# Twelve converted experts instead of 21, chunked activations, and six experts loaded while the gate is computed

## The diff under test

`HT`, `qT` and `mT` are laid out by chunks of 512 tokens, so that the place of a chunk is free once it has been used, and the expert buffers (10, not 11) and the tiles of the expert stage are put into those places. Twenty experts are loaded directly and twelve converted; six of the direct ones (slots 0 to 5) are loaded during the front. The last three converted experts loaded ahead (slots 9, 6, 7) wait for their own places and not for the second gather. The stream of `x` rows has six buffers, not seven.

```diff
-NPC = 21
+NPC = 12
-        HT = rg(O_HT, 8 * 2304).rearrange("p (k n) -> p k n", k=8)
+        HTc = rg(O_HT, 4 * 4096).rearrange("p (c k n) -> p c k n", c=4, k=8)
+        HTx = rg(O_HT + 32768, 8 * 256).rearrange("p (k n) -> p k n", k=8)
+        def HT(k, t0, n):
+            if t0 >= L:
+                return HTx[:, k, t0 - L:t0 - L + n]
+            return HTc[:, t0 // 512, k, t0 % 512:t0 % 512 + n]
...
-        DIRECT = (0, 1, 11, 13, 16, 18, 21, 23, 25, 28, 30)
+        DIRECT = (0, 1, 2, 3, 4, 5, 10, 12, 13, 15, 16, 18, 20, 21, 23, 24, 26, 28, 29, 31)
...
-        O_XW = [O_WS + 16384, O_WS + 20480, O_KV, O_KV + 4096, O_KV + 8192, O_PB + 4096, O_PB + 8192]
+        O_XW = [O_WS + 16384, O_WS + 20480, O_PB + 8192, O_PB + 4096, O_QO, O_QO + 4096]
...
+        DX_AT = {17: 2, 25: 3, 27: 4, 35: 5}
...
-                if i in (6, 10, 13, 16, 20, 25):
+                if i in (12, 21):
                     yield "pc", i
+                if i in DX_AT:
+                    yield "dx", DX_AT[i]
...
-        O_WX = [O_E, 40960, 61440, O_MD + 4096, 73728, 86016, 98304, 110592, 122880, 135168, 147456]
+        O_WX = [O_E, O_KV, O_HT, O_HT + 12288, O_MT, O_MT + 12288, O_HT + 24576, O_WS, O_MD + 4096, O_PB]
...
                 elif what == "early":
                     e.wait_ge(p_gb, 2 * NGU)
-                    for p in (2, 3):
+                    for p in (8,):
...
+            def direct(p):
+                r0 = expert_of(p) * 128
+                e.dma_start(out=wx[p], in_=wmoe_d[r0:r0 + 128, :]).then_inc(d_wx[p], 16)
...
-            e.wait_ge(p_rp, 4)
-            precast(1)
             e.wait_ge(p_rp, 7)
             win_load(2, W_CX1)
             m2_load(0)
-            precast(1)
             e.wait_ge(p_rp, 12)
-            precast(1)
-            e.wait_ge(p_rp, 16)
             precast(1)
...
-                if i in (1, 4, 7, 10, 13, 17, 20, 23, 26, 29):
+                if i in (1, 4, 7, 10, 13, 17, 20, 23):
                     precast(1)
             e.wait_ge(p_yl, 32)
             win_load(1, W_GB1)
+            e.wait_ge(p_pv, 32)
+            direct(1)
             for what, arg in behind_gate():
...
+                elif what == "dx":
+                    if arg == 2:
+                        e.wait_ge(p_gb, 32)
+                    elif arg == 3:
+                        e.wait_ge(p_gb, 48)
+                    elif arg == 4:
+                        e.wait_ge(p_wo, 16)
+                    else:
+                        e.wait_ge(p_wo, 24)
+                    direct(arg)
...
                     m2_load(6)
                     m2_load(7)
-                    r0 = expert_of(1) * 128
-                    e.dma_start(out=wx[1], in_=wmoe_d[r0:r0 + 128, :]).then_inc(d_wx[1], 16)
+                elif what == "row" and arg == 15:
+                    e.wait_ge(p_wo, 32)
                     for i in range(NG):
                         for h in range(2):
                             e.memset(xg[i][h], 0.0).then_inc(g_z, 1)
...
-            e.wait_ge(d_xg[1], 32)
-            e.wait_ge(v_pos, 2 * NQ)
             e.wait_ge(p_lg, 16)
             for i in range(NH):
                 e.wait_ge(d_hr[i], 64)
-            for p in range(4, NB):
-                converted(p)
+            converted(9)
+            e.wait_ge(p_md, md_m2(7))
+            converted(6)
+            converted(7)
```

More of the change, by code:

```diff
@@ L66, in build_program @@
         O_LG = O_E + 12288
-        HT = rg(O_HT, 8 * 2304).rearrange("p (k n) -> p k n", k=8)
+        HTc = rg(O_HT, 4 * 4096).rearrange("p (c k n) -> p c k n", c=4, k=8)
[4 more added lines that the diff above has]
+            return HTc[:, t0 // 512, k, t0 % 512:t0 % 512 + n]
         WSr = [rg(O_WS + i * 8192, 4096) for i in range(3)] + [rg(O_W3, 4096)]
-        qT = rg(O_QO, 8192).rearrange("p (j n) -> p j n", j=4)
+        qT = rg(O_QO, 8192).rearrange("p (c j n) -> p c j n", c=4, j=4)
         ucv = rg(O_UC, 8200).rearrange("p (j n) -> p j n", j=4)
@@ L72, in build_program @@
         wof = rg(O_UC, 8192).rearrange("p (k n) -> p k n", k=8)
-        mT = rg(O_MT, 16384).rearrange("p (k n) -> p k n", k=8)
+        mT = rg(O_MT, 16384).rearrange("p (c k n) -> p c k n", c=4, k=8)
         cvf = rg(O_MT, 8192, F32).rearrange("p (j n) -> p j n", j=4)
@@ L120, in build_program @@
         d_pc = [sem("d_pc%d" % i) for i in range(8)]
-        d_xw = [sem("d_xw%d" % i) for i in range(7)]
+        d_xw = [sem("d_xw%d" % i) for i in range(6)]
         d_hr = [sem("d_hr%d" % i) for i in range(4)]
-        d_wx = [sem("d_wx%d" % i) for i in range(11)]
-        d_wb = [sem("d_wb%d" % i) for i in range(11)]
+        d_wx = [sem("d_wx%d" % i) for i in range(10)]
+        d_wb = [sem("d_wb%d" % i) for i in range(10)]
         d_xg = [sem("d_xg%d" % i) for i in range(3)]
@@ L149, in build_program @@
         NPIECE_W = 2
+        NB = 10
         BF = [s in PRE for s in SEQ]
         def wx_ready(p):
-            n = sum((NPIECE_W if 1 < SEQ[q] < NE and not BF[q] else 1) for q in range(p % 11, p + 1, 11) if BF[q] == BF[p])
-            return (d_wb if BF[p] else d_wx)[p % 11], 16 * n
+            n = sum((NPIECE_W if 5 < SEQ[q] < NE and not BF[q] else 1) for q in range(p % NB, p + 1, NB) if BF[q] == BF[p])
+            return (d_wb if BF[p] else d_wx)[p % NB], 16 * n
         def w8(i):
@@ L171, in build_program @@
         wkv = WSr[3][:, 0:2048].rearrange("p (k n) -> p k n", n=256)
-        MSL = [mslot, mslot1] * 3 + [rg(20480, 4096), rg(28672, 4096)]
+        MSL = [mslot, mslot1] * 3 + [rg(O_HT + 24576, 4096), rg(O_WS, 4096)]
         MSW = [m.rearrange("p (k n) -> p k n", n=512) for m in MSL]
@@ L177, in rope_dst @@
             c, r = divmod(u, 5)
-            return (qT[:, r - 1, :] if r else kT)[:, c * 512:(c + 1) * 512]
+            return qT[:, c, r - 1, :] if r else kT[:, c * 512:(c + 1) * 512]
         def rope_stage():
@@ L339, in behind_gate @@
             yield "m2e", 7
-        O_WX = [O_E, 40960, 61440, O_MD + 4096, 73728, 86016, 98304, 110592, 122880, 135168, 147456]
-        NB = len(O_WX)
+        O_WX = [O_E, O_KV, O_HT, O_HT + 12288, O_MT, O_MT + 12288, O_HT + 24576, O_WS, O_MD + 4096, O_PB]
+        assert NB == len(O_WX)
         wx = [rg(o, 6144) for o in O_WX]
@@ L351, in build_program @@
         NG = 3
-        xg = [[rg((2 * i + h) * 2048, 1024) for h in range(2)] for i in range(NG)]
-        xgT = [rg(12288 + i * 4096, 2048).rearrange("p (k n) -> p k n", n=256) for i in range(2)]
-        yb = [[rg(o + h * 4096, 1024, F32) for h in range(2)] for o in (20480, 28672, 53248)]
+        xg = [[rg(O_UC + (2 * i + h) * 2048, 1024) for h in range(2)] for i in range(NG)]
+        xgT = [rg(O_MT + 24576 + i * 4096, 2048).rearrange("p (k n) -> p k n", n=256) for i in range(2)]
+        yb = [[rg(o + h * 4096, 1024, F32) for h in range(2)] for o in (O_WS + 16384, O_QO + 8192, O_CS)]
         NY = len(yb)
-        FG = rg(36864, 1024, F32)
+        FG = rg(O_QO, 1024, F32)
         TB = (0, 1); UB = (2, 3); DB = (4, 5, 6, 7)
@@ L378, in idx_col @@
             return lov[:, c:c + 1], lov[:, c + 1:c + 2].bitcast(F32)
-        xf = [rg(61440 + i * 4096, 1024, F32) for i in range(16)]
-        junk2 = rg(O_KV, 1024)
+        xf = [rg(O_QO + 4096 + i * 4096, 1024, F32) for i in range(16)]
+        junk2 = rg(O_HT, 1024)
         def pe_front(e):
@@ L389, in tok @@
             def tok(t0, n):
-                return lambda k: HT[:, k, t0:t0 + n]
+                return lambda k: HT(k, t0, n)
             e.wait_ge(a_scb, 1)
@@ L434, in rope_unit @@
                         rope_rot(u - 1)
-                    ins = e.matmul(ps[PAIRS[u % 2][0]][:], lhsT=w[:, k, n0:n0 + 128], rhs=HT[:, k, c * 512:(c + 1) * 512], start=k == 0, stop=k == 7)
+                    ins = e.matmul(ps[PAIRS[u % 2][0]][:], lhsT=w[:, k, n0:n0 + 128], rhs=HT(k, c * 512, 512), start=k == 0, stop=k == 7)
                 ins.then_inc(p_rp, 1)
@@ L440, in values @@
                     for k in range(8):
-                        ins = e.matmul(ps[6 + g % 2 if g < 4 else 7][:, i * 128:(i + 1) * 128], lhsT=HT[:, k, t * 128:(t + 1) * 128], rhs=wkv[:, k, 128:256], start=k == 0, stop=k == 7)
+                        ins = e.matmul(ps[6 + g % 2 if g < 4 else 7][:, i * 128:(i + 1) * 128], lhsT=HT(k, t * 128, 128), rhs=wkv[:, k, 128:256], start=k == 0, stop=k == 7)
                 ins.then_inc(p_kv, 1)
@@ L527, in scores @@
                         ins = e.matmul(ps[2 * (sc % 2) + hh][:, i * 256:(i + 1) * 256], lhsT=kT[hh * 64:(hh + 1) * 64, kc:kc + 128],
-                                       rhs=qT[hh * 64:(hh + 1) * 64, 2 * u["kvh"]:2 * u["kvh"] + 2, u["qc0"]:u["qc0"] + 128], start=True, stop=True)
+                                       rhs=qT[hh * 64:(hh + 1) * 64, u["qc0"] // 512, 2 * u["kvh"]:2 * u["kvh"] + 2, u["qc0"] % 512:u["qc0"] % 512 + 128], start=True, stop=True)
                 ins.then_inc(p_sc, 1)
@@ L592, in pe_front @@
                     for k in range(4):
```

(31 more changed lines are left out.)

## What the kernel has to compute

```python
mod = silu(c) @ w_ada + b_ada                      # 6 vectors of 1024
h  = modulate(rmsnorm(x), sh1, sc1)                # and hc from the context
b, cg, xin, q, k, v, ga, gb = split_in(h @ w_in)   # 512,512,512,512,128,128,1024,1024
ya = short_conv_branch(b, cg, xin) @ w_a           # depthwise, 3 taps
yb = window_attention(rope(q), rope(k), v, k_ctx, v_ctx, sink) @ w_b
x  = x + g1 * ((sigmoid(ga) * ya + sigmoid(gb) * yb) @ w_o)
h  = modulate(rmsnorm(x), sh2, sc2)
# 32 experts in 4 groups, top-1 group, top-2 experts inside it, FF width 256
for e in range(32):
    a, u = split(h @ w_up[e], 2)
    y = y + combine[:, e:e+1] * ((silu(a) * u) @ w_down[e])
out = rmsnorm(x + g2 * y) * final_g
```

## Baseline

| what | before |
|---|---|
| time, median of 3 runs | 1079.53 us (1077.86 to 1086.71) |
| the profiled execution: its own time / span of its slowest core | 1075.77 / 1074.1 us |
| TensorE busy, share of the span | 734.6 us, 68% |
| DMA moved | 188.99 MB, mean 176 GB/s |
| software queue / SyncE's queue, share of 16 engines | 64.4% / 24.4% |
| HBM read / written | 237.79 / 90.21 MB |
| 60 to 120 us: TensorE busy, DMA share | 48.85 us of 60, 1.00 |
| 120 to 200 us: TensorE busy, DMA share | 57.89 us of 80, 1.02 |
| 200 to 400 us: TensorE busy, DMA share | 193.06 us of 200, 0.83 and 1.02 |
| 400 to 450 us: TensorE busy, DMA share | 28.75 us of 50, 1.01 |
| 600 to 650 us: TensorE busy, DMA share | 13.62 us of 50, 0.69 |
| 700 to 950 us: TensorE busy | 163.73 us of 250 |

### Its profile

The page is one execution under the profiler, slowest core; times in us unless marked ns, Lnnn a source line. Parts: engine busy times, 40 slices in busy tenths (PEclk is TensorE's granted clock), DMA queues, the critical chain, the costliest instruction groups (busy, mean ns, idle before and its releaser), DMA issues. The chain is left out here.

```text
span 1074.1 us, 15672 instructions; the slowest of 8 cores (1047.9 to 1074.1 us)
## 1 busy us (share of the span) xinstructions
PE 734.6 (68%) x5100; PEld 431.4 (40%) x5100; DVE 540.7 (50%) x1042; ACT 372.2 (35%) x694; POOL 349.6 (33%) x336
## 2 busy tenths in 40 slices
PE   0468956999999983799976427666556668689400
PEld 0334422444555531344554205445344445467300
DVE  0158632556888882433544564434334335357443
ACT  0356321306666630134545502212112112133152
POOL 4000000004555520011130545745246445567300
PEclk9999987999999986899998767978678778889855
DMA  9999999868999999969996956999999989894389
GB/s 178 223 243 151 134 128 169 149 99 108 111 106 147 116 134 176 166 130 177 183 185 200 160 167 183 231 227 215 210 232 228 228 182 215 194 185 86 56 274 354
DMA packets 73716, 188.99 MB, mean 176 GB/s; under 512 B 15509, under 2 KB 16021, under 8 KB 69792
## 3 DMA queue, kind: packets, MB, share of 16 engines
q0 software_dynamic: 39904, 100.93, 64.4%
q1 hardware_dynamic: 30736, 81.04, 24.4%
q10 hardware_dynamic: 2992, 5.96, 1.8%
HBM read 237.79 MB, written 90.21 MB: 305 GB/s over the span
## 5 line engine op out<-in xcount | busy, mean ns | idle before, releaser
L386 PE MATMUL ps<-s_B 128*128 128x512 bf16 (+1 forms) x968 | 214.4, 372 | 19.4 <-DMA s_B<-win 18.5
L1418 POOL DMA_INDIRECT acc_rows<-s_B,s_slst x64 | 101.9, 1593 | 141.6 <-DVE s_B L1251 130.0
L386 PEld LDWEIGHTS ps<-s_B 128*128 128x128 bf16 x968 | 92.0, 100 | 119.3 <-issue 34.4
L673 PE MATMUL ps<-s_B 128*128 128x256 bf16 x1088 | 126.6, 275 | 3.9 <-ACT s_B L883 2.3
L659 PE MATMUL ps<-s_identb,s_B 128*128 128x128 bf16 x544 | 50.9, 268 | 108.6 <-DMA s_B<-h_rows,s_slst 108.6
L883 ACT ACTIVATE s_B<-ps,s_B,s_A 128x256 bf16<-128x256 bf16 x136 | 65.7, 564 | 167.5 <-PE ps L659 161.6
L673 PEld LDWEIGHTS ps<-s_B 128*128 128x128 bf16 x1088 | 107.1, 99 | 27.6 <-issue 11.7
L806 ACT ACTIVATE s_B<-ps 128x512 bf16<-128x512 f32 (+1 forms) x184 | 84.4, 535 | 70.5 <-PE ps L527 70.5
L1231 DVE TENSOR_SCALAR s_B<-ps,s_A,s_B 128x256 bf16<-128x256 bf16 x136 | 46.4, 403 | 123.5 <-PE ps L659 111.7
L688 PE MATMUL ps<-s_B 128*128 128x512 bf16 x272 | 87.4, 479 | 7.4 <-DVE s_B L1239 3.9
L659 PEld LDWEIGHTS ps<-s_identb,s_B 128*128 128x128 bf16 x544 | 45.0, 122 | 114.1 <-issue 113.8
(11 more groups left out here) (182 smaller groups left out, 993.2 us busy)
## 6 DMA issues: line engine op xcount, KB each, us to landing
w_cast<-wmoe POOLq DMA_DIRECT2D x21, 1536.0 KB, 29.7
s_B<-w_cast SPq DMA_DIRECT2D x19, 1536.0 KB, 51.2
s_B<-x SPq DMA_DIRECT2D x27, 512.0 KB, 19.3
s_B<-wmoe POOLq DMA_DIRECT2D x18, 768.0 KB, 24.5
s_B<-wada POOLq DMA_DIRECT2D x12, 1024.0 KB, 25.6
s_B<-win POOLq DMA_DIRECT2D x8, 1024.0 KB, 20.6
acc_rows<-s_B SPq DMA_DIRECT2D x16, 512.0 KB, 16.1
s_B<-acc_rows SPq DMA_DIRECT2D x16, 512.0 KB, 12.5
```

The source lines that it names most:

```text
L386: ins = e.matmul(out, lhsT=w[:, k, c0:c0 + n], rhs=x(k), start=k == 0, stop=k == 7)
L673: ins = e.matmul(ps[UB[q]][:, j * 256:(j + 1) * 256], lhsT=wup_v(b)[:, k, c0:c0 + 128], rhs=xgT[s % 2][:, k, :], start=k == 0, stop=k == 7)
L1418: e.indirect_dma_start(out=acc_d, out_offset=bass.IndirectOffsetOnAxis(ap=idx_col(SEQ[p], h)[0], axis=0), in_=yb[p % NY][h], in_offset=Non ...
```

## Timing with the edit

The edit saved 5.0% of the run time.

The changed kernel takes 1023.6 us (median of 4 runs, 1022.85 to 1034.5) against 1078.69 us of the kernel before on the same chip (4 runs, 1075.8 to 1086.71). The ratio is 0.950, with a 95% interval of 0.942 to 0.958: 5% faster. The profiled execution has a span of 1021.5 us on its slowest core, core 3 (before: 1074.1 us, core 0). TensorE is busy about as long (722.6 us against 734.6), DMA moves 176.41 MB instead of 188.99, HBM is read 223.64 MB and written 76.05 MB.

The account below looks back on a forecast made before the run. DMA was taken to bound the kernel where the change acts. 1079.5 - 32 (front waits) + 12 (expert stage) gave about 1059, taken as 1058 us, between 1036 and 1084.

Parts of the forecast that it names:

- Where TensorE waited and for what: Front: TensorE waits 20.3 us for a modulation weight, 18.5 us for the second gate weight, both behind conversions on GpSimd's queue.
- The first wait to shrink by 17 and the second by 15: Front: modulation weight wait 17 us shorter, second gate weight wait 15 us shorter, so the gate comes 32 us earlier.
- Direct loads behind it lie under busy TensorE: Behind the second gate weight: direct loads are hidden while TensorE is busy; no time was added for them.
- 15 reloads become about 8, which takes 43 us away: Expert stage: fewer reloads on the hardware queue, at about 6.2 us each, save 43 us of DMA work.
- the expert stage 12 us longer: Expert stage: five more direct loads add 65 us, fewer reloads take 43 away, 10 comes back; net 12 us longer.
- The strongest way to slower: Expert stage: gathers queue behind extra direct loads, all 65 us paid, about 1102 us; slower by over 1%: 0.16.
- Starting the last three reloads ahead of the first expert: Before the expert stage: three last reloads start in the idle stretch before the first expert; part of 10 us back.
- 10 us term: Expert stage: three reloads started in idle time and first gathers not competing with seven reloads give 10 us back.

## Afterwards

### Why the prediction was right in kind and wrong in size

The kernel was forecast at 1058 us (1036 to 1084), faster by 21 us; it took 1023.6, faster by 55. The main cause is the order on GpSimd's software queue: weights that TensorE needed next no longer stand behind conversions. With three conversions put back ahead of the modulation weights the kernel gives back 2.1% (ratio to the kernel before 0.971 instead of 0.950), and the start of the gate moves from 372.2 to 396.9 us; with the two ahead of the second gate weight put back it gives back 2.3% (0.973), and the next stretch grows from 28.9 to 51.3 us. Together these two edits return 47 of the 51 us that the two stretches had gained.

**Where TensorE waited and for what: right.** The prediction named the wait of 20.3 us for a modulation weight and of 18.5 us for the gate weight, and said that both stood behind conversions on one queue. Both vanished, and each came back when only its conversions did. The Trainium skill, "DMA: Bandwidth & Descriptors", section "SWDGE vs HWDGE vs iDMA", says that a DMA which casts can be issued only from GpSimd; so as long as DMAs do the casting, weights and conversions here share that queue, and what is left to choose is their order in the program. By the same page of the Trainium skill, section "Two DMAs through the same engine are not ordered", descriptors within one queue of an engine start in order. The traces agree: gate and projection weights (`win`) issued between 120 and 200 us landed in 30.1 us before and in 11.3 after.

**"The first wait to shrink by 17 and the second by 15", 32 us: mis-sized; measured 51.4 (23.4 and 28.0).** This is 19 of the 34 us by which the forecast missed. Two things failed. The waits went away whole, as the queue had three conversions of 13 us less ahead of a 20 us wait, and two ahead of an 18.5 us wait; there was no reason to keep 3 us of each. And the term took only the wait, not what follows it. After each stall TensorE ran at the lower of its two clock levels (granted clock 0.50, 1.2 GHz): eight products took 3.57 us and not 1.89, and the granted clock was a mean 0.85 from 120 to 200 us and 0.79 from 400 to 450, against 1.00 in both after. The Trainium skill, "TensorE: Matmul & The Clock Gate", Part 1, calls the throttled clock the default that activity releases; the doubled times right after each wait fit that. Slow products and small waits behind the first stall were 5 us. Behind the second they were 10, most of it one more wait of 7.7 us, of the output projection for weights that VectorE could not scale before a piece of `wo` (the output projection's weights) had landed. Putting the two conversions back did not bring that last wait back, so what made that piece late is not shown.

**"Direct loads behind it lie under busy TensorE": half right.** The stretch of the gate and the routing kept its length (192.4 us before, 193.5 after) though two of the six conversions that the program issues alongside the gate and the output projection are left. But the loads are not free: with slots 4, 5 and 8 not filled there, and 9, 6 and 7 held back, it took 180.5 us instead of 194.2 (cores 0 to 5).

**"15 reloads become about 8, which takes 43 us away", the expert stage 12 us longer: wrong; measured 2.4 us shorter.** This is the other 14 of the 34 us. The 15 came from a window that began 10 us after the stage did. Four more of the 19 reloads had been issued in those 10 us and did all or most of their moving inside the stage. The row that the forecast read shows it: it has 29.55 MB on that queue, and 15 reloads of 1.57 MB make 23.6. So eleven reloads left the stage, not seven, at 5.2 us each and not 6.2, and took 57 us with them and not 43. The five direct loads cost 49 us, 9.8 each, and not 65 at 13, a price from the conversions of the front. DMA work in the stage thus fell by 7.6 us instead of growing by 22. Two runs show the two sides. With only four slots full at the start, as before the change, the stage was 22.5 us longer. With five of its direct loads turned into reloads of another expert's weights (a measurement, not a usable kernel) it was 15 us shorter, of 20.5 us of DMA work saved, and the kernel took 1013.96 us where the one before took 1087.96, a ratio of 0.932. So the net of -2.4 us is about 15 lost on more expensive loads and 23 won on a fuller start, with 5 or so left over, which is within the 6 us by which traces of an untouched expert stage differ; the shorter ring (10 buffers, not 11) is in it.

**The strongest way to slower, the gathers of token rows queued behind the direct loads with 65 us paid in full: did not happen.** The software queue was busy 80.3% of the stage, not all of it, and five direct loads cost 15 us there against reloads.

**Starting the last three reloads ahead of the first expert, worth part of a 10 us term: open.** With these three held back again until the second gather and the routing were done, the expert stage grew by 3 to 9 us in the trace, depending on the trace it is set beside, while the timed ratio stayed at 0.949 (0.942 to 0.956).

The chunked layout of the activations was not run alone. It is what frees the places for the ten early slots; the products of the front take the same time with it (10.52 us for 48 products of 512 columns in both).

### What to carry to other kernels

When one queue carries both weights that are needed next and work for later, look at each wait of the bounding engine and count what was issued ahead of the transfer that ends it; moving or dropping just those transfers returned here the whole wait and the slow products behind it. Count the transfers of a stage in a window that begins where the stage begins, and follow the bytes to both ends; compare queues on the same core or over all of them when each core has its own data. Filling buffers during an earlier stage pays here by 22.5 us for six experts and costs 14 us where they are filled. Saved DMA time did not come back in full, as the DMA engines were idle for part of the stage: 20.5 us saved gave 15, and 30 us added cost 22.5.

### What the runs showed of the hardware

Loading 1.57 MB in bfloat16 from a float32 source cost 9.8 us of the 16 DMA engines (49.0 us for five), the bfloat16 reload 5.2 us (56.7 us for eleven): a little under twice, where the bytes read are twice. With five direct loads made reloads, and with six slots no longer filled ahead, three quarters of the change in DMA work showed in the stage's length (15.1 of 20.5 us, 22.5 of 30.4). The early fill of slots is not free either: the stretch that carries their loads was 13.7 us longer for it, though TensorE waits for none of these loads there.
